# Compression weights, rotary embedding and the order of work in the attention stages of a two-block kernel

## The chip, the cores and the metric

One core of one Trainium2 chip runs the whole program. The metric is the device time of one execution in microseconds (us). All data are fp32. A product with a weight is done as three products of split halves: WH and XH are the rounded upper halves of weight and activation, WL and XL what is left. Products of activations with one another are plain fp32.

## The reference, cut to what matters

Two blocks run one after the other on a sequence of 256 rows of width 1024. The first has two layers (delta rule and HGRN2 mixers, each with a feed-forward). The second has the two attention layers that the change touches. Its first layer (stage `n` in the kernel) has 16 query heads over 4 key heads and three kinds of keys:

```python
q, kc, vc, ks, vs, kw, vw, gl = jnp.split(h @ w_in, split_idx, axis=-1)
q, ks, kw = rope(q, pos), rope(ks, pos), rope(kw, pos)   # x1*cos - x2*sin, x2*cos + x1*sin
kc_c = compress(kc, ...)    # windows of 32 rows + position, gelu(flat @ w1) @ w2
vc_c = compress(vc, ...)    # flat is 2048 long, w1 is 2048 x 256
kc_c = rope(kc_c, cmp_end)
out = gate0 * attend(q, kc_c, vc_c) + gate1 * attend(q, ks, vs) + gate2 * attend(q, kw, vw)
```

With 256 rows every block of 64 is selected and the window holds all rows, so both attentions are causal over all keys. The second layer (stage `s`) has 2 key heads, a band of 128 rows, a sink term, and rotary embedding of queries and keys.

## The kernel before, in words

Activations lie transposed, 128 features on the partitions by 256 rows. `plan` lists all weight chunks in order of use, 1 MB each (128x2048). SyncE's `load(i)` brings chunk i into one of three slots of `RAW` when the former chunk of the slot has been split. ScalarE's `chunk()` copies the next one to `WH`, VectorE's `chunk()` subtracts (`low`) into `WL`, both three slots deep, and TensorE's `feat` runs 48 products of 256 columns over it. Each engine has one queue, written out by hand and served in order; a wait stops all that is behind it. `ps` deals out 8 PSUM banks in turn; whoever takes a bank waits until it was emptied. A `fence` waits for all three engines to be through a stage.

Stage `n`, TensorE's order: chunks `kc`, `vc`, `k` 0, `k` 1; `cmp_in` moves the raw compressed keys and values to both halves of the partitions by products with constants loaded from `cd`; `hidden(n, hf)` multiplies the windows `cxv` with the four chunks of `cmp_w1`, which pass through the ring `RAW` unsplit (`as_is`) and give 60 output rows each; `rope_k` and `rope_q` swap halves of 32 features by products with constant matrices; `gl` are the gates; then the query chunks 0 to 3. After that come 16 units `u` (head pair `t_`, row half `j`). In a unit TensorE does `scores`, VectorE finds maxima (`tops`), ScalarE the exponentials (`soft`), VectorE scales (`weigh`), TensorE transposes (`turn`), ScalarE copies, TensorE multiplies with the values (`av`), two and three units behind the scores. The value chunks `v` 0 and 1 and the compressed attention (`cmp_scores`, `cmp_soft`, `cmp_turn`) stand among the first units. `project` closes the stage.

Stage `s` has chunks `kv`, `q` 0 to 3 and eight units of the same make-up, `q` 2 and 3 among them. In both, ScalarE copies a query chunk out of PSUM (`q raw`), TensorE swaps its halves, VectorE multiplies with cosine and sine and adds, 256 columns at a time:

```python
tt(tmp, ps[key][:, 256:512], SINq, ALU.mult, ...)
tt(Q[:, s], RAWQ[:, s], COSq, ALU.mult, ...)
tt(Q[:, s], Q[:, s], tmp, ALU.add, ...)
```

L407 and L410 are TensorE's helpers `mm` and `tr`, L1222, L1225 and L1265 ScalarE's, L1932 to L1944 VectorE's; L1798 is `soft` of stage `n`.

## Time and profile before

| | |
|---|---|
| median of 3 timed runs | 1591.09 us (1590.78 to 1593.4) |
| profiled execution, its own time | 1591.71 us |
| its span, first to last instruction | 1589.9 us |
| granted clock, mean | 0.994 |
| TensorE matmul busy | 97% |
| VectorE, ScalarE busy | 74%, 61% |
| read from memory | 243 MB |

A row of a timeline gives start and duration in us, then engine, line, operation, `out<-in`, for TensorE also stationary and moving shape; an fp32 product counts as two instructions. Neighbouring products overlap at their ends, so starts tell more than durations. In brackets stands how long the engine was idle before, and what ended that. The granted clock is 1.00 at 2.4 GHz and 0.50 at 1.2 GHz.

### The profile page before, as it was taken

What the parts mean: (1) busy time and instruction counts of PE and PEld (TensorE: products, weight loads), DVE (VectorE), ACT (ScalarE), POOL (GpSimd) and SP (SyncE); (2) the same over time, 40 slices, a digit from 0 to 9 for tenths busy, and PEclk for the clock granted to TensorE, in tenths of its full rate; (3) what the DMA queues carried; (4) which work ended last, traced back from release to release, by engine and by line L of the source; (5) the groups of instructions that cost most, each with busy time, mean ns of one, the idle gap of its engine ahead of it and who ended that gap; (6) DMA issues with size and microseconds to landing.
All of it is one profiled execution on the core that took longest, in us unless ns stands there. A gap on an engine that the chain in (4) does not pass through costs nothing.

```text
span 1589.9 us, 31250 instructions
## 1 busy us (share of the span) xinstructions
PE 1548.1 (97%) x13494; PEld 1460.2 (92%) x13494; DVE 1179.4 (74%) x1665; ACT 974.5 (61%) x1440; POOL 2.8 (0%) x10
## 2 busy tenths in 40 slices
PE   8999999999999999999999999989999998999998
PEld 7999999999989999999999887958999987799997
DVE  6899657777668799467777566866888677688864
ACT  7676864665547777665656451476777555677753
POOL 0000000000000000000000000000000000000000
PEclk9999999999999999999999999989999999999999
DMA  7523145555544321354655544501655543165551
GB/s 280 177 91 107 56 151 190 200 196 180 196 160 161 133 101 62 111 208 160 212 182 189 186 166 154 177 6 54 212 186 186 189 163 133 53 206 189 186 189 53
DMA packets 35849, 246.15 MB, mean 155 GB/s; under 512 B 4096, under 2 KB 4480, under 8 KB 6656
## 3 DMA queue, kind: packets, MB, share of 16 engines
q1 hardware_dynamic: 35712, 244.15, 44.5%
q8 instruction: 106, 1.74, 0.4%
q14 instruction: 31, 0.25, 0.0%
HBM read 243.09 MB, written 1.05 MB: 154 GB/s over the span
## 4 chain that ended last, share of the span: by engine, by line
PE 81%; DVE 12%; ACT 4%; DMA 1%; issue 1%; SPq 0%; DVEq 0%; ACTq 0%
PE PS L407 80%; DVE WL L1932 3%; DVE SB L1941 2%; DVE SB L1932 2%; ACT SB L1222 1%; ACT WH L1225 1%; DVE SA L1932 1%; DMA RAW<-w_in 1%; PE PS L410 1%; ACT SB L1225 1%; DVE SB L2200 1%; DVE SB L1936 0%; ACT SB L1798 0%; DVE SA L1941 0%; DVE SA L2102 0%
## 5 line engine op out<-in xcount | busy, mean ns | idle before, releaser
L407 PE MATMUL PS<-XH,WH 128*128 128x256 f32 (+1 forms) x2536 | 715.9, 282 | 11.5 <-DVE WL L1932 4.4
L407 PE MATMUL PS<-XL,WH 128*128 128x256 f32 (+1 forms) x2536 | 712.9, 281 | 0.0
L407 PE MATMUL PS<-XH,WL 128*128 128x256 f32 (+1 forms) x2536 | 712.6, 281 | 0.0
L1225 ACT CAST WH<-RAW 128x2048 fp32r<-128x2048 f32 (+1 forms) x229 | 427.0, 1865 | 369.9 <-PE PS L407 343.5
L1932 DVE TENSOR_TENSOR WL<-RAW,WH 128x2048 fp32r<-128x2048 f32 (+1 forms) x229 | 511.3, 2234 | 136.4 <-ACT WH L1225 132.3
L407 PEld LDWEIGHTS PS<-XH,WH 128*128 128x128 f32 (+1 forms) x2536 | 477.4, 188 | 18.6 <-issue 6.6
L407 PEld LDWEIGHTS PS<-XL,WH 128*128 128x128 f32 (+1 forms) x2536 | 475.4, 187 | 3.1 <-issue 2.4
L407 PEld LDWEIGHTS PS<-XH,WL 128*128 128x128 f32 (+1 forms) x2536 | 474.9, 187 | 0.4
L407 PE MATMUL PS<-INHL,WH 128*128 128x512 f32 (+1 forms) x1216 | 334.5, 344 | 1.2 <-DVE INHL L1932 1.2
L407 PE MATMUL PS<-INHL,WL 128*128 128x256 f32 x960 | 270.0, 281 | 0.0
L407 PEld LDWEIGHTS PS<-INHL,WH 128*128 128x128 f32 x1216 | 210.0, 188 | 29.2 <-ACT INHL L1225 1.5
L407 PEld LDWEIGHTS PS<-INHL,WL 128*128 128x128 f32 x960 | 181.1, 189 | 0.0
L1932 DVE TENSOR_TENSOR SB<-PS,SM 128x512 f32<-128x512 f32 (+2 forms) x109 | 74.5, 683 | 76.3 <-PE PS L407 71.2
L1932 DVE TENSOR_TENSOR SB<-SB 128x512 f32<-128x512 f32 (+2 forms) x160 | 108.2, 677 | 14.8 <-ACT SB L1222 11.3
L1941 DVE SCALAR_TENSOR_TENSOR SB<-SB,PR 128x254 f32<-128x254 f32 (+2 forms) x212 | 95.6, 491 | 15.0 <-ACT SB L1222 11.4
L1225 ACT COPY SB<-PS 128x512 f32<-128x512 f32 (+3 forms) x120 | 63.0, 542 | 64.2 <-PE PS L407 43.2
L1222 ACT ACTIVATE SB<-SB,PR 128x256 f32<-128x256 f32 x132 | 78.3, 593 | 0.0
L1222 ACT ACTIVATE SB<-SB 128x512 f32<-128x512 f32 (+3 forms) x103 | 65.8, 641 | 15.6 <-DVE SB L1932 8.4
L407 PE MATMUL PS<-SB 64*64 64x64 f32 (+2 forms) x1680 | 73.0, 227 | 1.0 <-DVE SB L2204 0.8
L407 PEld LDWEIGHTS PS<-SB 64*64 64x64 f32 (+1 forms) x1680 | 66.3, 140 | 4.6 <-DVE SB L2204 1.0
L1265 ACT ACTIVATE XH<-X,PR 128x256 fp32r<-128x256 f32 x64 | 28.7, 500 | 57.2 <-DVE X L1932 31.4
L407 PE MATMUL PS<-SA 128*64 128x64 f32 (+5 forms) x736 | 60.7, 282 | 1.2 <-DVE SA L1932 1.2
(145 smaller groups left out, 1307.6 us busy)
## 6 DMA issues: line engine op xcount, KB each, us to landing
RAW<-w_in SPq DMA_DIRECT2D x51, 1024.0 KB, 4.9
RAW<-w_up SPq DMA_DIRECT2D x44, 1024.0 KB, 4.8
RAW<-f_in SPq DMA_DIRECT2D x44, 1024.0 KB, 4.9
RAW<-w_down SPq DMA_DIRECT2D x22, 1024.0 KB, 4.9
RAW<-f_out SPq DMA_DIRECT2D x22, 1024.0 KB, 4.8
RAW<-a_w_in SPq DMA_DIRECT2D x10, 1024.0 KB, 4.9
RAW<-w_out SPq DMA_DIRECT2D x8, 1024.0 KB, 4.8
RAW<-w_bdn SPq DMA_DIRECT2D x4, 1024.0 KB, 4.8
```

The source lines that it names most:

```text
L407: return e.matmul(out, l, r, start=start, stop=stop, skip_group_check=True)
L410: return e.transpose(out, x, ident[0:k, 0:k])
L1222: e.activation(out, x, f, bias=bias, scale=scale).then_inc(*A.up(*key, of=of))
L1225: e.copy(out, x).then_inc(*A.up(*key, of=of))
L1265: e.mul(halves_of(st)[0][:, s], X[:, s], norm_gain(st, k)).then_inc(*A.up("x hi", st, k))
L1932: e.tensor_tensor(out, x, y, op).then_inc(*V.up(*key, of=of))
L1941: e.scalar_tensor_tensor(out=out, in0=x, scalar=s, in1=y, op0=op0, op1=op1).then_inc(*V.up(*key, of=of))
L2200: e.copy_predicated(out, m, data).then_inc(*V.up(*key, of=of))
```

## The change

The four chunks of `cmp_w1` leave the ring. Chunk 0 is loaded at entry 112 of the plan, in the second feed-forward, into free columns of `SB`, the others at entries 140 and 141 into `SA`, after the fence of stage `n`. `hidden()` now runs 32 products in pairs, keys' on output rows 0 to 59 and values' on 64 to 123 of one bank. `cmp_in` is done by VectorE alone, reading from the other half of the partitions, with a second copy of the positions turned by 64. For the rotary embedding VectorE multiplies PSUM with sine (`SN`) and cosine (`rope_in`), ScalarE copies `SN` by quarters of 32 partitions to its neighbour quarter (`turned_halves` into `TN`), and VectorE subtracts (`q_out`, `k_out`); ScalarE copies the finished keys to the other half of the partitions. Query chunk 3 of stage `n` stands between the scores of units 0 and 1, `cmp_turn` in unit 3, ScalarE's exponentials of units 1 and 2 before the values. VectorE splits the chunk `vc` before the last sums of squares, and `square_sum` stands at k = 6 of `vc` instead of 3.

```diff
-        for c in [4, 5, 6, 8, "w0", "w1", "w2", 10, "w3", 0, 1, 2, 3, 7, 9]:
...
+        for c in [4, 5, 6, 8, 10, 0, 1, 2, 3, 7, 9]:
+plan.append((a["a_w_gl"], 8 * 48) if c == 10 else (a["a_w_in"][c], 2048))
...
-        CD_LOADS = {141: "n", 193: "s"}
+        FIRST_CMP_LOAD, CMP_LOADS = 112, 140
...
+        SN = [SB[:, 12800:13312], SA[:, 8960:9472]]
+        TN = [SA[:, 10496:11008], SA[:, 8192:8704]]
...
+        KU = [SB[:, 8192:8704], SB[:, 8704:9216]]
...
+        CW = [SB[:, 10752:12800], SA[:, 0:2048], SA[:, 4096:6144], KK]
...
+        HID = [SB[64 * n:64 * n + 60, 11424:11680] for n in range(2)]
...
-def rope_tile(key, src, plain, rot, n=256):
...
-def rope_q(st, c):
...
-    def cmp_in(n, raw_, copied):
...
-    def hidden(n, hf):
...
+    def hidden():
+        p = bank(st, "hid")
+        for n in range(2):
+            w.wait_ge(*V["cx", st, n])
+        for hf in range(2):
+            for n in range(2):
+                w.wait_ge(*s_cw[2 * n + hf]["cw"])
+            for q in range(8):
+                for n in range(2):
+                    last = mm(p[64 * n:64 * n + 60, 0:256], cxv[n][:, 8 * hf + q, :], CW[2 * n + hf][:, q * 256:q * 256 + 256],
+                              hf == 0 and q == 0, hf == 1 and q == 7)
+        last.then_inc(*P.up("ps", st, "hid"))
+        ps.give(st, "hid")
...
-    def rope_k(n):
...
-    feat((st, "vc"), st=st, opens=st, at=3)
+    feat((st, "vc"), st=st, opens=st)
...
-    cmp_in(0, kc_raw, V["kc raw"])
...
-    cmp_in(1, vc_raw, V["vc raw"])
-    hidden(0, 0)
     rs_turned(st)
-    rope_k(0)
-    hidden(0, 1)
-    hidden(1, 0)
-    rope_k(1)
+    hidden()
     narrow((st, "gl"), 48, st)
-    hidden(1, 1)
     q_chunk(0)
...
-    rope_q(st, 1)
-    q_chunk(3)
-    rope_q(st, 2)
...
+        w.wait_ge(*V["rope q", st, t_ // 2])
+        for n in range(2):
+            w.wait_ge(*V["rope k", st, n])
+            w.wait_ge(*A["rope k", st, n])
...
+            if u == 0:
+                q_chunk(3)
             if 1 <= u < 3:
                 tokm((st, "v", u - 1), st)
                 ps.give(st, "v", u - 1)
-            if u == 0:
-                rope_q(st, 3)
             if u == 1:
                 cmp_scores()
-            if u == 4:
-                cmp_turn()
         if 0 <= u - 2 < 16:
             turn(u - 2)
+        if u == 3:
+            cmp_turn()
...
-            if t_ < 3:
-                rope_q(st, t_ + 1)
...
+def turned_halves(st, name, i, width=512):
+    w.wait_ge(*V[name + " in", st, i])
+    if name == "q":
+        waits(*([V["rope q", st, i - 2]] if i > 1 else [V["rope k", st, 0 if st == "s" else i]]))
+    for j in range(4):
+        cp(TN[i % 2][QUART[j], 0:width], SN[i % 2][QUART[j ^ 1], 0:width], name + " turned", st, i)
...
+    def both_halves(n):
+        w.wait_ge(*V["rope k", st, n])
+        for h in range(2):
+            cp(KKv[HALF[1 - h], h:4:2, n], KKv[HALF[h], h:4:2, n], "rope k", st, n)
+    chunk()
+    chunk()
+    chunk()
+    turned_halves(st, "k", 0)
+    turned_halves(st, "k", 1)
+    w.wait_ge(*P["ps", st, "hid"])
+    for n in range(2):
+        act(HID[n], ps[st, "hid"][64 * n:64 * n + 60, 0:256], ACT.Gelu_apprx_tanh, "hid", st, n, of=ps.out(st, "hid"))
...
-    for c in range(4):
...
+    chunk()
+    both_halves(0)
+    both_halves(1)
+    w.wait_ge(*P["ps", st, "glT"])
+    act(gl, v3(ps[st, "glT"][:, 0:96], 2), ACT.Exp, "gl exp", scale=-1.0, of=ps.out(st, "glT"))
+    chunk()
+    turned_halves(st, "q", 0)
+    chunk()
+    turned_halves(st, "q", 1)
+    chunk()
+    turned_halves(st, "q", 2)
...
+        if u == 1:
+            turned_halves(st, "q", 3)
+        if 1 <= u < 3:
+            soft(u)
+        if u == 1:
+            chunk()
+        if u == 2:
+            w.wait_ge(*V["pc in"])
+            o = PC.rearrange("p (h n) -> p h n", n=16)[:, :, 0:15]
+            act(o, o, ACT.Exp, "pc exp")
         if 1 <= u < 3:
             values(u - 1)
         if 0 <= u - 2 < 16:
             turn(u - 2)
-        if u < 16:
+        if u == 0 or 3 <= u < 16:
             soft(u)
         if u == 3:
-            w.wait_ge(*V["pc in"])
-            o = PC.rearrange("p (h n) -> p h n", n=16)[:, :, 0:15]
-            act(o, o, ACT.Exp, "pc exp")
-        if u == 4:
             w.wait_ge(*P["ps", st, "pct"])
...
-    def q_raw(c):
...
-    q_raw(0)
+    chunk()
+    turned_halves(st, "k", 0, 256)
     heads_kv()
     tables("exp_and_others")
-    q_raw(1)
+    w.wait_ge(*V["rope k", st, 0])
+    for h in range(2):
+        cp(KK[HALF[1 - h], h * 256:h * 256 + 256], KK[HALF[h], h * 256:h * 256 + 256], "rope k", st, 0)
+    turned_halves(st, "q", 0)
+    chunk()
+    turned_halves(st, "q", 1)
     A.note("fs", st)
...
+    if nxt == "n":
+        chunk()
     squares_x(2)
     squares_x(3)
-    chunk()
+    if nxt != "n":
+        chunk()
...
-def rope_q(st, c):
...
-def rope_k(bank, out, i, *key):
...
+def rope_in(st, name, i, x, out, cos, sin, of):
+    if name == "q":
+        waits(*([A["q turned", st, i - 2], V["rope q", st, i - 2]] if i > 1 else
+                [A["k turned", st, 0 if st == "s" else i]] if i == 0 or st == "n" else []))
+    n = x.shape[-1] // 256
+    x, sn = v3(x, n), v3(SN[i % 2][:, 0:256 * n], n)
+    tt(sn, x, sin.unsqueeze(1).to_broadcast([128, n, 256]), ALU.mult, name + " in", st, i, of=of)
+    tt(v3(out, n), x, cos.unsqueeze(1).to_broadcast([128, n, 256]), ALU.mult, name + " in", st, i, of=of)
+def q_in(st, c):
+    waits(P["ps", st, "q", c, 0], V["angles", st])
+    rope_in(st, "q", c, ps[st, "q", c, 0][:, :], RAWQ[:, c * 512:c * 512 + 512], COSq, SINq, ps.out(st, "q", c, 0))
+def q_out(st, c):
+    s = slice(c * 512, c * 512 + 512)
+    waits(A["q turned", st, c], V["q in", st, c])
+    tt(Q[:, s], RAWQ[:, s], TN[c % 2], ALU.subtract, "rope q", st, c)
...
-    chunk()
...
-    chunk()
     scaled(vc_raw, (st, "vc", 0), "vc raw")
+    chunk()
...
     def cmp_in(n):
-        pe = par("pe_k" if n == 0 else "pe_v", 0, 16).unsqueeze(2).to_broadcast([128, 16, 15])
...
         for g in range(4):
...
+            x = (kc_raw, vc_raw)[n][:, g // 2 * 256:g // 2 * 256 + 256].rearrange("p (i q) -> p q i", q=16)
+            src = HALF[g % 2]
+            for h in range(2):
+                pe = par(("pe_k", "pe_v")[n] + ("" if h == g % 2 else "_turned"), 0, 16).unsqueeze(2).to_broadcast([128, 16, 15])
+                tt(cxv[n][HALF[h], :, g * 15:g * 15 + 15], x[src, :, h:h + 15], pe[src], ALU.add, "cx", st, n)
...
-    def keys(n):
...
+    def k_in(n):
+        waits(P["ps", st, "k", n, 0], V["angles", st])
+        rope_in(st, "k", n, ps[st, "k", n, 0][:, :], KU[n], COSr, SINr, ps.out(st, "k", n, 0))
+    def k_out(n):
+        waits(A["k turned", st, n], V["k in", st, n])
+        for h in range(2):
+            tt(KKv[HALF[h], h:4:2, n], v3(KU[n], 2)[HALF[h]], v3(TN[n], 2)[HALF[h]], ALU.subtract, "rope k", st, n)
     w.wait_ge(*V["angles", st])
-    chunk()
     cmp_in(0)
-    chunk()
     cmp_in(1)
+    k_in(0)
+    k_in(1)
+    chunk(2)
+    e.memset(PC, 0.0).then_inc(*V.up("PC 0"))
+    turn_rs(st, 1.0)
+    w.wait_ge(*P["ps", st, "hid"])
+    k_out(0)
+    k_out(1)
+    w.wait_ge(*P["ps", st, "gl"])
+    tt(glT, ps[st, "gl"][0:48, 0:256], rs[0:48, :], ALU.mult, "gl", st, of=ps.out(st, "gl"))
     chunk()
     w.wait_ge(*A["r1"])
     scale_x("fin1", "final_norm", r1, X)
-    turn_rs(st, 1.0)
-    keys(0)
-    chunk(2)
-    keys(1)
-    w.wait_ge(*V["rope k", 1, 3])
-    e.memset(PC, 0.0).then_inc(*V.up("PC 0"))
-    chunk()
-    w.wait_ge(*P["ps", st, "gl"])
-    tt(glT, ps[st, "gl"][0:48, 0:256], rs[0:48, :], ALU.mult, "gl", st, of=ps.out(st, "gl"))
-    chunk()
-    chunk()
+    q_in(st, 0)
...
+    q_out(st, 0)
+    q_in(st, 1)
...
-    w.wait_ge(*V["rope k", 1, 3])
-    rope_q(st, 0)
...
+    q_out(st, 1)
+    q_in(st, 2)
...
-    rope_q(st, 1)
-    chunk()
-    rope_q(st, 2)
+    chunk()
+    q_out(st, 2)
...
+        if u < 16:
+            tops(u)
+        if u == 0:
+            q_in(st, 3)
+        if u == 1:
+            q_out(st, 3)
         if 1 <= u < 3:
             chunk()
-        if u == 1:
-            rope_q(st, 3)
-        if u < 16:
-            tops(u)
-        if 2 <= u < 4:
-            cmp_soft(u - 2)
+        if u == 2:
+            cmp_soft(0)
         if 0 <= u - 1 < 16:
             weigh(u - 1)
+        if u == 2:
+            cmp_soft(1)
...
-    waits(V["angles", st])
-    for g in range(2):
-        rope_k((st, "rope k", g), KK[:, g * 256:g * 256 + 256], g, "rope ks", g)
-    chunk()
-    w.wait_ge(*V["rope ks", 1])
-    rope_q(st, 0)
+    waits(V["angles", st], A["kv"])
+    rope_in(st, "k", 0, kv[:, 0:256], KU[0][:, 0:256], COSr, SINr, None)
+    waits(A["k turned", st, 0], V["k in", st, 0])
+    for h in range(2):
+        tt(KK[HALF[h], h * 256:h * 256 + 256], KU[0][HALF[h], 0:256], TN[0][HALF[h], 0:256], ALU.subtract, "rope k", st, 0)
+    q_in(st, 0)
+    chunk()
+    q_in(st, 1)
+    q_out(st, 0)
...
-            rope_q(st, t_ + 1)
+            q_out(st, t_ + 1)
+        if t_ < 2:
+            q_in(st, t_ + 2)
...
-    if i in CD_LOADS:
-        st = CD_LOADS[i]
-        for s in fence("f0", st):
+    if i == FIRST_CMP_LOAD:
+        for s in fence("f0", "f1"):
             w.wait_ge(*s)
-        e.dma_start(CD, a["cd"]).then_inc(*s_cd.up(st))
-        if st == "n":
-            e.dma_start(W2, a["cmp_w2"]).then_inc(*s_w2.up("w2"))
-            e.dma_start(MV, a["mv"]).then_inc(*s_mv.up("mv"))
+        e.dma_start(CW[0], a["cmp_w1"][0]).then_inc(*s_cw[0].up("cw"))
+    if i == CMP_LOADS:
+        for s in fence("f0", "n"):
+            w.wait_ge(*s)
+        e.dma_start(CW[2], a["cmp_w1"][2]).then_inc(*s_cw[2].up("cw"))
+        e.dma_start(CW[1], a["cmp_w1"][1]).then_inc(*s_cw[1].up("cw"))
+    if i == CMP_LOADS + 1:
+        e.dma_start(CW[3], a["cmp_w1"][3]).then_inc(*s_cw[3].up("cw"))
+        e.dma_start(W2, a["cmp_w2"]).then_inc(*s_w2.up("w2"))
+        e.dma_start(MV, a["mv"]).then_inc(*s_mv.up("mv"))
```

## Rows read from the trace of the kernel before

**Rows 1.** The page: busy time by engine, and two groups of instructions.
```profile
PE 1548.1 (97%) x13494; PEld 1460.2 (92%) x13494; DVE 1179.4 (74%) x1665; ACT 974.5 (61%) x1440; POOL 2.8 (0%) x10
...
L1932 DVE TENSOR_TENSOR WL<-RAW,WH 128x2048 fp32r<-128x2048 f32 (+1 forms) x229 | 511.3, 2234 | 136.4 <-ACT WH L1225 132.3
...
L1932 DVE TENSOR_TENSOR SB<-PS,SM 128x512 f32<-128x512 f32 (+2 forms) x109 | 74.5, 683 | 76.3 <-PE PS L407 71.2
```

**Rows 2.** Windows: us, busy (count) by engine, granted clock, DMA share, GB/s.
```profile
937.60:1051.80 114.20, 104.96 (x728) 89.20 (x726) 75.40 (x152) 41.48 (x78) 0.53 (x2) 0.96 0.41 147
1051.80:1088.60 36.80, 35.17 (x302) 23.12 (x302) 29.15 (x101) 30.44 (x114) 0.00 (x0) 1.00 0.01 1
1299.20:1351.10 51.90, 45.85 (x355) 40.38 (x353) 43.05 (x105) 30.40 (x69) 0.00 (x0) 0.97 0.38 128
```

**Rows 3.** Waits of TensorE, 925 to 1100: us in total, times, longest.
```profile
PE PS L410 <- DVE SB L1932: 3.7, 1, 3.7
PE PS L407 <- DVE WL L1932: 2.0, 1, 2.0
PE PS L407 <- ACT SB L1225: 1.1, 2, 0.8
PE PS L410 <- ACT SB L1222: 0.9, 1, 0.9
```

**Rows 4.** TensorE's timeline: start, us, tiles, shapes, count, idle before and releaser.
```profile
954.49 0.47 PE L407 MATMUL PS<-XH,WH 128*128 128x256 f32 x1
...
960.34 1.89 PE L407 MATMUL PS<-SB,SA 128*128 128x256 f32 x8
962.16 3.66 PE L407 MATMUL PS<-RAW,SA 128*60 128x256 f32 x16
...
965.98 3.72 PE L407 MATMUL PS<-SB,SA 128*128 128x256 f32 x16
...
1001.27 1.05 PE L407 MATMUL PS<-SA,SB 128*128 128x128 f32 x8
...
1014.57 1.02 PE L407 MATMUL PS<-SB,C 128*128 128x256 f32 x4
...
1046.23 2.31 PE L410 MATMUL PS<-C,SB 128*128 128x128 f32 x8 [3.69 <-DVE SB L1932]
...
1056.55 1.09 PE L407 MATMUL PS<-SB,SA 128*64 128x128 f32 x16
1057.57 1.13 PE L407 MATMUL PS<-SA 64*128 64x512 f32 x4
...
1313.39 1.89 PE L407 MATMUL PS<-SB,SA 128*128 128x256 f32 x8
...
1322.75 0.93 PE L407 MATMUL PS<-SA 64*128 64x128 f32 x8 [0.62 <-DVE SA L1932]
...
1346.87 0.87 PE L410 MATMUL PS<-C,SB 128*128 128x128 f32 x6 [3.17 <-DVE SB L1936]
```

**Rows 5.** Groups by form, 930 to 1095: busy us, mean ns, idle before.
```profile
L407 PEld LDWEIGHTS PS<-RAW,SA 128*60 128x60 f32 x64 | 8.3, 133 | 5.7 <-issue 0.9
```

**Rows 6.** ScalarE's timeline.
```profile
1040.18 1.10 ACT L1225 COPY SB<-PS 128x512 f32<-128x512 f32 x2
```

**Rows 7.** VectorE's timeline.
```profile
934.73 2.81 DVE L1932 TENSOR_TENSOR SB<-SB 128x512 f32<-128x512 f32 x4
...
953.65 3.47 DVE L1932 TENSOR_TENSOR SA<-PS,PR 64x240 f32<-64x240 f32 x8 [1.99 <-PE PS L407]
```

**Rows 8.** Short windows, columns as in rows 2.
```profile
932.00:940.00 8.00, 5.99 (x51) 5.78 (x50) 7.22 (x12) 6.73 (x10) 0.00 (x0) 1.00 0.01 2
942.00:948.00 6.00, 6.00 (x46) 5.79 (x45) 2.02 (x6) 3.32 (x6) 0.53 (x2) 1.00 1.01 414
1041.00:1051.00 10.00, 6.10 (x34) 3.79 (x30) 5.62 (x19) 4.97 (x20) 0.00 (x0) 0.50 0.01 2
...
1348.00:1351.00 3.00, 3.00 (x17) 1.69 (x16) 2.09 (x10) 2.29 (x11) 0.00 (x0) 0.50 0.00 0
```

More of the change, by code:

```diff
@@ L162, in program @@
         s_mv = line("s_mv_loaded", 16)
-        s_w2, s_cd, s_out = line("s_w2_loaded", 16), line("s_cd_loaded", 16), line("s_out_stored", 16)
+        s_cw = [line(f"s_cw_loaded{i}", 16) for i in range(4)]
+        s_w2, s_out = line("s_w2_loaded", 16), line("s_out_stored", 16)
         def par(name, i=0, n=1):
@@ L197, in program @@
         COS, SIN = C[:, CN_COS:CN_COS + 256], C[:, CN_SIN:CN_SIN + 256]
-        plan, as_is = [], set()
+        plan = []
         def mix_plan(l):
@@ L237, in program @@
         ffn_plan(a["f2_in1"], a["f2_out1"])
-        split = [i for i in range(len(plan)) if i not in as_is]
-        nth = {i: n for n, i in enumerate(split)}
         MIXERS = (0, 68)
-        CD_LOADS = {141: "n", 193: "s"}
+        FIRST_CMP_LOAD, CMP_LOADS = 112, 140
         slot, slot_former, last_in = [], [], [None] * NRAW
@@ L369, in program @@
         kcr, KCc, tmpc = SB[:, 10720:10784], SB[:, 10784:10848], SB[:, 10848:10912]
-        HID = [SB[0:60, 11424 + 256 * n:11680 + 256 * n] for n in range(2)]
+        HID = [SB[64 * n:64 * n + 60, 11424:11680] for n in range(2)]
         KC = SB[:, 1024:1152]
@@ L902, in ffn @@
                 down(st, nxt)
-            def rope_tile(key, src, plain, rot, n=256):
-                p = bank(*key)
-                if plain is not None:
-                    mm(p[:, 0:n], plain, src, True, True)
-                mm(p[:, 256:256 + n], rot, src, True, True).then_inc(*P.up("ps", *key))
-                ps.give(*key)
-            def rope_q(st, c):
-                w.wait_ge(*A["q raw", st, c])
-                for i in (2 * c, 2 * c + 1):
-                    rope_tile((st, "rope q", i), RAWQ[:, i * 256:i * 256 + 256], None, cn("ROT"))
@@ L916, in nsa @@
             def nsa():
                 st = "n"
-                def cmp_in(n, raw_, copied):
-                    w.wait_ge(*copied)
-                    w.wait_ge(*s_cd["n"])
-                    for g in range(4):
-                        p = bank(st, "cx", n, g)
-                        mm(p[:, 0:256], (d0, d1)[g % 2], raw_[:, (g // 2) * 256:(g // 2) * 256 + 256], True, True) \
-                            .then_inc(*P.up("ps", st, "cx", n, g))
-                        ps.give(st, "cx", n, g)
@@ L928, in hidden @@
-                def hidden(n, hf):
-                    i = next(use)
-                    w.wait_ge(*s_raw[slot[i]]["raw", i])
-                    w.wait_ge(*V["cx", st, n])
-                    p = ps[st, "hid", n]
-                    for q in range(8):
-                        last = mm(p[0:60, 0:256], cxv[n][:, 8 * hf + q, :], raw(i)[:, q * 256:q * 256 + 256],
-                                  hf == 0 and q == 0, hf == 1 and q == 7)
-                    last.then_inc(*P.up("ps", st, "hid", n, hf))
-                    P.note("w", i)
-                    if hf:
-                        ps.give(st, "hid", n)
+                def hidden():
[11 more added lines that the diff above has]
+                    ps.give(st, "hid")
@@ L943, in hidden_turn @@
                     w.wait_ge(*A["hid", st, n])
+                    r = slice(64 * n, 64 * n + 60)
                     for hd in range(2):
-                        last = tr(p[:, hd * 60:hd * 60 + 60], HID[n][:, hd * 128:hd * 128 + 128], k=60)
+                        last = e.transpose(p[:, hd * 60:hd * 60 + 60], HID[n][:, hd * 128:hd * 128 + 128], ident[r, r])
                     last.then_inc(*P.up("ps", st, "hidT", n))
                     ps.give(st, "hidT", n)
-                def rope_k(n):
-                    kr = (ks_raw, kw_raw)[n]
-                    w.wait_ge(*A["k raw", n])
-                    for g in range(4):
-                        rope_tile((st, "rope k", n, g), kr[:, (g // 2) * 256:(g // 2) * 256 + 256],
-                                  (d0, d1)[g % 2], (dr0, dr1)[g % 2])
                 def q_chunk(c):
@@ L1148, in scores @@
                 def scores(t_):
[L1149 to L1150 removed]
+                    w.wait_ge(*V["rope q", st, t_ // 2])
+                    w.wait_ge(*V["rope k", st, 0])
+                    w.wait_ge(*A["rope k", st, 0])
                     g = t_ // 4
@@ L2746, in swa @@
                 turn_rs(st, 1.0)
-                waits(V["angles", st])
-                for g in range(2):
-                    rope_k((st, "rope k", g), KK[:, g * 256:g * 256 + 256], g, "rope ks", g)
+                waits(V["angles", st], A["kv"])
[4 more added lines that the diff above has]
+                q_in(st, 0)
                 chunk()
-                w.wait_ge(*V["rope ks", 1])
-                rope_q(st, 0)
+                q_in(st, 1)
+                q_out(st, 0)
                 V.note("fs", st)
@@ L2944, in constants @@
     put("ROT", rot)
-    cd = np.concatenate([(s == (64 * g + (p % 64 + r) % 64)[None, :]) for r in (0, 32) for g in range(2)], axis=1)
     inv = f(10000.0) ** (-np.arange(32, dtype=f) / f(32))
```

98 lines of the change are left out of this document (17 added, 81 removed).

## The prediction

> **What bounds the kernel now.** I read the page first: the TensorE row and the chain of work that ended last. TensorE is busy 97% of the span [rows 1], so only what TensorE no longer has to do, or no longer waits for, can move the end. The change touches two stretches, so I next asked for the windows of the first attention (end of the `kc` chunk at 937.6 us to the scores of unit 5 at 1051.8) and of the second (1299.2 to 1351.1) [rows 2]. They hold 9.2 and 6.1 us of TensorE idleness, at a granted clock of 0.96 and 0.97. The middle row of that group, the steady units between them, is 36.8 us long and the change leaves it alone. TensorE's list of waits says what the idleness is [rows 3]; its timeline prices single steps [rows 4]; one row by form has the weight loads of the hidden layers [rows 5]; the timelines of ScalarE and VectorE give the prices of what takes their place [rows 6, 7]; short windows show the clock around idle spots and the speed of the transfers [rows 8].
>
> The profiled execution took 1591.71 us (span 1589.9), the median of the three timed runs is 1591.09; I sum against the first and take off 0.6 us.
>
> **Steps that leave TensorE in the first attention.** `cmp_in` issues 4 fp32 products of 256 columns, twice: the row of one set is 1.89 us, and the next step starts 1.82 us after it (1.5 after the other set): 3.4 us. `rope_k` issues 8 such products, twice: 3.72 us a set, 7.3 in all. `rope_q` issues 2 products, four times: 1.02 us a pair with its tail, 3.5 in all. Together 14.2 us [rows 4].
>
> **The hidden layers in two column groups.** The same 32 products stand in 4 sets of 8 at 3.66 us [rows 4], 14.5 us. Paired on columns 0 to 63 and 64 to 127, a pair could take the time of one (7.3 us) or of two (14.5). The nearest rows: the value products of an odd unit are 8 fp32 products of 128 columns, alternating between the two column halves, 1.02 us from their start to the next step's; the 4 products of 128 columns that use the whole width take 1.05 us [rows 4], about 0.13 against 0.25 us each. That is a ratio of 0.52 to 0.6; I take 0.55: 7.9 us, a gain of 6.6.
>
> The Trainium skill (TensorE: Matmul & The Clock Gate, section "Part 3: Packing small matmuls") says that a weight load overlaps a matmul in flight only when the row group differs. Here both halves of a pair use all 128 rows, so by that rule the pairs would run one after another and the gain would be nil; the value products just named use all rows too and the trace doesn't agree. I keep it as a rival.
>
> **Waits that go.** Idle 2.0 us before the first product of `vc`: VectorE adds four tiles of squares (2.81 us) ahead of the low halves it waits for [rows 3, 7]. With the chunk moved ahead of those sums, its subtraction (2.23 us, [rows 1]) starts at 934.7 and ends at 936.9, before `kc` ends. What is late next is the chunk of `k` 0: 939.8 to 942.0, needed at 944.8, and the sums are needed for `sq`, now at k = 6 of `vc` (941.9) and done at 939.8. No cost. Idle 3.7 us before the transpose of the compressed weights, and 1.1 and 0.9 around the first units [rows 3]; with 1.5 in smaller ones that have no row here 7.2. They go because the last query chunk (5.7 to 5.9 us of dense products, as from 954.49 to 960.34 [rows 4]) stands between the scores of units 0 and 1, and the transposes stand in unit 3 behind a softmax that ScalarE now does ahead of the values. Sum of waits 9.2. After the long one TensorE ran at a granted 0.50 (1.2 GHz) for the step of 2.31 us and what follows until 1051 [rows 4, 8]; the five steps from 1046.2 to 1051.8 take 2.5 us longer than the same steps at 2.4 GHz. This goes too.
>
> **What comes in.** I laid the four queues out, each operation with its row, from 937.6 on.
> - VectorE: `cmp_in` is 16 additions of 64x240. The same ones out of PSUM take 3.47 us per 8 [rows 7]; out of SBUF I know no row, so 5.3 (the pace of 0.33 us of a plain 256-column operation) to 6.9 us. They start at 949.9, after the two scalings, and end between 955.2 and 956.8. TensorE wants them at 956.4, when `k` 1 is done: 0 to 0.5 us of idleness.
> - The compression weights: 1 MB is in long before (it goes out in the second feed-forward; the ring's chunk behind it lands its 2.6 us later and is still two chunks, over 11 us, ahead of its products), 3 MB go out at 939.8 behind the fence that the old small loads had, with 0.2 + 0.5 MB of small ones and then the ring's next chunk. The transfers reach 414 GB/s while queued [rows 8], so the last quarter lands near 951, the chunk of `q` 0 near 954, that of `q` 1 near 957. They are cast at 954 and 957 and wanted at 967 and 974: hidden, with 10 us in hand. SyncE waits at that fence where it waited for the same operations before.
> - ScalarE: each query chunk gets 4 copies of 32x512 instead of one of 128x512, which costs 0.5 to 0.6 us (two in 1.10) [rows 6]; copies of a quarter of the partitions are as long in columns, so 1.9 us against 0.5, 2.3 at most by that row; with a quarter of the partitions in each they could also cost less. Two sets for the keys and 4 copies that fill the other half of the keys are new, 5.8 us. They replace two copies (1.1 us) and lie between 958 and 971, while TensorE is in the hidden layers, gates and `q` 0; the keys are wanted at 987. Behind them on ScalarE wait the two gelus and the cast of `q` 2, which end at 965.5 and 969.3 and are wanted at 973 and 981.
> - VectorE: a query chunk is 3 operations of 128x512 (0.68 us a row, 0.60 apart [rows 1]), 1.9 us instead of six of 256 columns at 2.3; keys the same way, 5.4 instead of 10.5 us. It comes out lighter.
> With these, TensorE's order runs: hidden layers 956.8 to 964.7, `gl` to 967.4, `q` 0 to 973, `q` 1 973.9 to 979.6, `q` 2 to 986.5, scores 0 at 987, `q` 3 to 993, scores 1, `v` 0 to 999.9, compressed scores to 1003.4, scores 2, `v` 1 to 1010.1, scores 3 at 1010.9, transposes of unit 1 (they wait some 0.9 us for the bank of `v` 1) and of the compressed weights to 1014.4, scores 5 at 1018.5. Before it is 1051.8: 33.3 us. The sum of parts says 14.2 + 6.6 + 9.2 + 2.5 - 1.3 of new stalls = 31.2. I take 32, range 28 to 34. From there each two units cost the 5.9 us they cost now.
>
> **The second attention.** TensorE loses the key rotation (4 of the 8 products in the row at 1313.39, beside the transposes: 1.75 us) and four query pairs (3.5 us) [rows 4]. But the keys now go through VectorE, ScalarE, VectorE, ScalarE with nothing of TensorE's between `q` 1 and scores 0. VectorE has angles and the low halves of a chunk until 1314.6, the key products until 1315.4, ScalarE's four copies until 1317.0, VectorE's subtraction and the products of `q` 0 until 1319.1, another chunk until 1321.3, products of `q` 1 to 1322.6, subtraction for `q` 0 to 1323.2. Scores 0 start at 1323.3, where they start at 1322.75 now [rows 4], and TensorE, done with `q` 1 at 1319.1, idles 3.8 us: the 5 us taken off are given back there. The later stall of 3.2 us before the transposes of unit 1 [rows 4] shrinks, since VectorE no longer has six rotary operations ahead of weighing unit 1: scores 4 end at 1346.2 instead of 1351.1, 4.9 us earlier.
>
> What does the idle 3.8 us do to the clock? The 2.0 us ahead of `vc` left it at 1.00, the 3.2 us ahead of unit 1's transposes were followed by a granted 0.50 from 1348 to 1351 [rows 8], with 1.7 us of work lost before it rose again. I count one such stretch: 4.9 - 1.7 = 3.2, taken as 3, range -1 to 5. The Trainium skill (TensorE: Matmul & The Clock Gate, section "HAM oscillation") warns that gaps between bursts of matmuls bring the half clock back. The trace agrees.
>
> **Sum:** 1591.7 - 32 - 3 = 1556.7 in the profiled execution, 1556.0 as median. The table of the page and everything outside the two stretches stay.
>
> **Rivals.**
> - Column groups take turns. The gain of 6.6 us falls away: 1562.6. For it: the 64 weight loads take 0.133 us each, 8.3 in all [rows 5], and they would have to overlap too. Against it: the value products.
> - The new carriers are late. Place: units 0 to 2, where ScalarE has the copies of `q` 3, softmax of unit 1, two casts and the values in a row, and VectorE waits for the first cast before it weighs unit 0. If each quarter copy costs 0.8 rather than 0.48 us and the additions from SBUF are slower than from PSUM, the stalls grow by 2 us at the hidden layers, 4 in the units and one more stretch at 1.2 GHz in each attention, 2 x 1.7: 9.4 us, 1565.4. For it: VectorE and ScalarE are the releasers of every wait on the list [rows 3]. Against it: each has several us in hand in my layout.
> - Slower than before: the clock. With 21 us of products gone and a thinner mix, TensorE could be granted 1.2 GHz through both attentions. Some 116 us of its work remain from 937.6 to the end of the units; each us of work done at 0.50 costs a us. It turns into a loss from 35 us of such work on, and all of it would give 1672. Against it: the trace shows the low level for 10 us here and 3 there, and 1.00 in the steady units, where nothing is dense [rows 2, 8].
> - Better than forecast: no stall in units 1 to 3 and no low clock in the second attention, 33.3 + 4.9: 1553.
>
> **How the numbers follow.** Forecast as it stands (1551 to 1560, the better case among it) 0.66; column groups in turn 0.12; late carriers 0.18; the clock 0.02; something within 0.2% of before 0.02. A measurement of this kernel tells 0.2% (3.2 us) from no change. So faster 0.96, same 0.02, slower 0.02. The range goes from 1550 (better case with 3 us of free transitions between kinds of product) to 1568 (late carriers together with a part of the column groups).
>
> **What would show it.** Right: no rows of rotary or compression input on TensorE; the hidden layers' products in about 8 us; no wait before `vc`; scores 5 about 33 us earlier relative to `kc`; in the second attention a new wait of 3 to 4 us before scores 0 with VectorE's rotary subtraction as releaser. Wrong: hidden layers at 14 us, a wait there for a transfer, a granted clock of 0.5 in units, or steady units longer than 5.9 us a pair.

## The result and the profile after

The changed kernel takes 1570.97 us (median of 4 runs, 1570.26 to 1572.08), the kernel before on the same chip 1592.24 (1590.78 to 1593.56). The ratio is 0.9865, with a 95% interval of 0.9851 to 0.9879: faster by 21.3 us, where 35 were forecast, and 3 us above the top of the range.

The page first; VectorE's subtractions [rows 1] keep their 2.23 us and TensorE's share goes up:

```profile
PE 1531.1 (98%) x13406; PEld 1450.6 (92%) x13406; DVE 1174.1 (75%) x1623; ACT 999.6 (64%) x1480; POOL 2.8 (0%) x10
...
L1900 DVE TENSOR_TENSOR WL<-RAW,WH 128x2048 fp32r<-128x2048 f32 (+1 forms) x229 | 511.4, 2234 | 133.9 <-ACT WH L1180 129.8
```

Then windows of the changed kernel. The first three answer to [rows 2] (end of `kc` to scores 5, the steady units, the second attention over the same length); the last three are stretches at a low clock. Columns as there.

```profile
943.75:1031.97 88.22, 84.68 (x663) 75.58 (x661) 71.73 (x126) 55.94 (x100) 0.54 (x2) 0.94 0.48 176
1031.97:1068.77 36.80, 35.14 (x302) 23.08 (x302) 29.16 (x101) 30.47 (x114) 0.00 (x0) 1.00 0.01 2
1281.04:1332.94 51.90, 43.44 (x356) 39.08 (x354) 42.57 (x100) 42.80 (x94) 0.00 (x0) 0.97 0.35 122
965.00:969.00 4.00, 3.45 (x19) 2.17 (x21) 3.97 (x6) 2.37 (x5) 0.00 (x0) 0.57 0.01 2
1012.95:1019.65 6.70, 6.70 (x31) 5.64 (x31) 4.85 (x12) 1.82 (x9) 0.00 (x0) 0.50 0.48 157
1306.30:1309.70 3.40, 3.40 (x18) 3.40 (x18) 0.79 (x4) 2.42 (x4) 0.00 (x0) 0.52 0.38 161
```

The first stretch fell from 114.2 to 88.2 us, not to 80.9 as laid out, and runs for some 10 us at about half the clock. The steady units are what they were.

TensorE's waits in the changed kernel, 930 to 1040 and then 1280 to 1350 (answering to [rows 3]):

```profile
PE PS L405 <- DVE SA L1900: 2.5, 1, 2.5
PE PS L408 <- ACT SA L1745: 0.6, 1, 0.6
PE PS L405 <- ACT SB L1180: 0.5, 1, 0.5
```
```profile
PE PS L408 <- DVE SB L1904: 7.6, 7, 1.9
PE PS L405 <- DVE SA L1900: 3.7, 1, 3.7
PE PS L405 <- DVE XL L1909: 1.2, 1, 1.2
```

Its timeline: first product of `kc`, the hidden layers with the wait ahead of them, first product of the gates, scores of unit 5:

```profile
938.06 0.28 PE L405 MATMUL PS<-XH,WH 128*128 128x256 f32 x1
...
965.55 0.65 PE L405 MATMUL PS<-SB,SA 128*60 128x256 f32 x1 [2.49 <-DVE SA L1900]
...
970.29 3.83 PE L405 MATMUL PS<-SA 128*60 128x256 f32 x33
...
974.06 0.32 PE L405 MATMUL PS<-XH,WH 128*48 128x256 f32 x1
...
1031.97 1.13 PE L405 MATMUL PS<-SA 64*128 64x512 f32 x4
```

`kc` starts at 938.1. In the kernel before it starts at 931.97: 6.1 us are lost ahead of everything that the change was meant to touch, with no wait and no low clock there. The dense products themselves are slower. Groups of TensorE from 300 to 400 us, in the first feed-forward, where both kernels run without a gap; first the kernel before, then the changed one:

```profile
L407 PE MATMUL PS<-XL,WH 128*128 128x256 f32 x284 | 79.8, 281 | 0.0
L407 PE MATMUL PS<-XH,WL 128*128 128x256 f32 x283 | 79.5, 281 | 0.0
L407 PE MATMUL PS<-XH,WH 128*128 128x256 f32 x284 | 79.0, 278 | 0.0
```
```profile
L405 PE MATMUL PS<-XH,WH 128*128 128x256 f32 x281 | 79.3, 282 | 0.0
L405 PE MATMUL PS<-XH,WL 128*128 128x256 f32 x280 | 79.0, 282 | 0.0
L405 PE MATMUL PS<-XL,WH 128*128 128x256 f32 x280 | 78.5, 280 | 0.0
```

851 products against 841 in the same 100 us. The third feed-forward has 1020 such products in a row; its first one and the first of the down projection behind them, before and after:

```profile
1117.83 0.47 PE L407 MATMUL PS<-XH,WH 128*128 128x256 f32 x1
...
1238.16 0.40 PE L407 MATMUL PS<-INHL,WH 128*128 128x512 f32 x1
```
```profile
1098.20 0.47 PE L405 MATMUL PS<-XH,WH 128*128 128x256 f32 x1
...
1220.03 0.39 PE L405 MATMUL PS<-INHL,WH 128*128 128x512 f32 x1
```

120.33 us against 121.83, or 118.0 against 119.4 ns each; this measure is called the pace below. The span's 20.1 us add up from starts in the two timelines: -6.1 to the start of `kc`, +25.9 to scores 5 (119.8 us before, 93.9 now), -1.7 and -1.7 in the dense stretches of the last two feed-forwards, +3.6 in the second attention (71.3 to 67.6 us from the first product of `kv` to the output projection).

### The profile page after: what moved, and what is told of

Same layout as the page of the kernel before. It is cut to its first block, busy times and chain, and to the rows that moved or that the text cites. A ratio compares the mean times of both kernels' runs of the same rounds, so it can differ in the third digit from the quotient of the medians.

```text
span 1569.8 us, 31057 instructions
## 1 busy us (share of the span) xinstructions
PE 1531.1 (98%) x13406; PEld 1450.6 (92%) x13406; DVE 1174.1 (75%) x1623; ACT 999.6 (64%) x1480; POOL 2.8 (0%) x10
## 4 chain that ended last, share of the span: by engine, by line
PE 80%; DVE 12%; ACT 5%; issue 1%; DMA 1%; SPq 0%; DVEq 0%; ACTq 0%
PE PS L405 80%; DVE WL L1900 3%; DVE SB L1909 2%; DVE SB L1900 2%; DVE SA L1900 2%; ACT SB L1177 1%; ACT WH L1180 1%; DMA RAW<-w_in 1%; ACT SB L1180 1%; DVE SB L2166 1%; PE PS L408 1%; DVE SB L1904 0%; ACT SB L1837 0%; DVE SA L1909 0%; DVE SA L2068 0%
## 5 line engine op out<-in xcount | busy, mean ns | idle before, releaser
L405 PE MATMUL PS<-XH,WH 128*128 128x256 f32 (+1 forms) x2536 | 724.8, 286 | 9.9 <-DVE WL L1900 3.6
L1180 ACT COPY SB<-PS 128x512 f32<-128x512 f32 (+3 forms) x110 | 57.0, 540 | 41.0 <-PE PS L405 31.5
L405 PE MATMUL PS<-SA 128*64 128x64 f32 (+6 forms) x784 | 68.5, 288 | 4.3 <-DVE SA L1900 4.3
```

The costliest lines, as they stand in the source:

```text
L405: return e.matmul(out, l, r, start=start, stop=stop, skip_group_check=True)
L1180: e.copy(out, x).then_inc(*A.up(*key, of=of))
```

## The experiments

Each kernel ran beside the kernel before on the same chip, whose median was 1592.3 to 1593.6 us there; the ratios are against that. Each pace and each trace is that of one profiled execution.

**Why are the dense products slower?** The change has two more tables of positions in the tensor `PR`:

```diff
-                    ("sinks", 16), ("pe_k", 16), ("pe_v", 16)]:
+                    ("sinks", 16), ("pe_k", 16), ("pe_v", 16),
+                    ("pe_k_turned", 16), ("pe_v_turned", 16)]:
```

32 columns are 128 bytes of each partition, and `XL`, `X`, `SB`, `SA` and the rest lie behind `PR`. By the addresses in the programs `XL` starts 32 bytes past a multiple of 256 before, 160 now; `XH` at 0 and `WH` and `WL` at 128 in both. The first kernel is the one before with 32 unused columns there:

```diff
         PR = sb("PR", P_W)
+        sb("gap", 32)
```

> The kernel before, with 32 unused columns (128 bytes of each partition) between the tensor PR and XL, so that XL and all behind it lie where the changed kernel has them. Nothing else differs. Placement theory: the three products of each dense step (XH by WH, XL by WH, XH by WL) go from 117.7 to 119.3 ns each, the stretch from 1090.4 to 1238.2 us grows from 147.8 to 149.4 us, the first product of kc starts 6.1 us later, and the whole is 10 us slower, 1602. Rival (the drift comes from other parts of the change: its instructions, its early load): 1592, period 117.7 ns.

1603.2 us, ratio 1.0064 (1.0051 to 1.0077): 10.3 us slower, `kc` at 937.9, and the pace is the changed kernel's, 121.83 us:

```profile
1128.31 0.47 PE L408 MATMUL PS<-XH,WH 128*128 128x256 f32 x1
...
1250.14 0.39 PE L408 MATMUL PS<-INHL,WH 128*128 128x512 f32 x1
```

The other way round, the changed kernel with the two tables behind everything else (`PT = sb("PT", 32)` as last tensor):

> The changed kernel with the two new tables of 16 columns in a tensor of their own behind all others, with a small load of their own, so that XL and all behind it lie where the kernel before has them. Placement theory: the period goes back to 117.7 ns and the time from 1571.0 to 1560.5 us. Rival (instructions or the early load): 1571, period 119.3 ns.

1562.6 us, ratio 0.9811 (0.9798 to 0.9824), `kc` at 931.8, pace 118.0 ns. That is 8.4 us faster than the changed kernel; 1.7 of the 10 went into more time at the low clock (table below).

Which tensor is it? The kernel before with only `XL` in the changed place, all behind it moved by a full 256 bytes; then with `XL` left and the rest moved by 128:

```diff
+        sb("gap0", 32)                  # first kernel only
         XL = sb("XL", 2048, R)
+        sb("gap1", 32)
```

> The kernel before with XL moved by 128 bytes (160 past a multiple of 256 instead of 32) and all that lies behind it by 256, so that only XL changes its place within 256 bytes. If XL's own place sets the pace: 119.4 ns a product in the two long stretches of 1020 products (121.8 us each instead of 120.3) and 1603 us, as when all was moved by 128 bytes. If it is what lies behind XL: 118.0 ns, 120.3 us and 1592.5.

> The kernel before with XL in its place and all that lies behind it moved by 128 bytes. If XL's own place sets the pace: 118.0 ns, 120.3 us for 1020 products and 1592.5 us. If it is what lies behind: 119.4 ns, 121.8 us and 1603. If both have a part, something between in both runs.

The first took 1601.1 us, ratio 1.0043 (1.0027 to 1.0058), pace 121.84 us; the second 1593.2, ratio 0.9997 (0.9987 to 1.0006), pace 120.34 us. Their rows:

```profile
1122.75 0.47 PE L409 MATMUL PS<-XH,WH 128*128 128x256 f32 x1
...
1244.59 0.39 PE L409 MATMUL PS<-INHL,WH 128*128 128x512 f32 x1
```
```profile
1120.03 0.47 PE L408 MATMUL PS<-XH,WH 128*128 128x256 f32 x1
...
1240.37 0.40 PE L408 MATMUL PS<-INHL,WH 128*128 128x512 f32 x1
```

So in these stretches the place of `XL`, the moving half of one product in three, sets the pace, and what lies behind it doesn't. All five traces with `XL` at 32 have 120.3 us in all four feed-forwards, all eight with `XL` at 160 have 121.8. The time is lost at one place of the three: averaged over the starts of the third feed-forward, the product of `XL` with `WH` starts 116.2 ns behind that of `XH` with `WH` in the kernel before and 119.7 in the changed one; the other two intervals grow by 0.1 and 0.7.

For the whole kernel the split is less clean. `kc` starts at 936.5 with `XL` alone moved (4.5 us later) and at 932.3 with the rest alone (0.3 later), against 6 with both, and the medians are 7.5, -0.4 and 10.3 us above the kernel before: a part of the loss outside these stretches comes only when both move, or by the clock. The Trainium skill (SBUF — State Buffer, section "Who interferes with whom") gives TensorE two read ports of its own, one for the moving operand and one for weight loads, and names the port pair that VectorE shares with GpSimd as the only place of contention. It has no part for the place of an operand; these runs show that there is one.

Other places were looked at, with `PR` behind `XL` (`XH`, gap, `XL`, `PR`), so that the place of the rest differs too (it begins 160, 32, 96 and 128 bytes past a multiple of 256 in the four):

> The changed kernel with XL directly behind XH, 8192 bytes of a partition away (before: 11552, changed: 11680), and PR behind XL; the rest lies as in the changed kernel. If the distance between XH and XL is what counts and a whole multiple of 256 bytes is best, the period comes down to between 115.5 (that of the down stages) and 117.7 ns: 1542 to 1561 us. If only the place that the kernel before has is good: 119.3 ns and 1571. If what counts lies behind XL (X, SB, SA): also 1571.

> The changed kernel with 128 unused bytes ahead of XH, XL directly behind it, then PR: XH and XL both begin 128 bytes past a multiple of 256, as the weights' halves WH and WL do. With XL directly behind XH, both at a multiple of 256, the period was 118.9 ns. If only the distance between XH and XL counts: 118.9 ns again and 1566.7 us. If the place against that of the weights counts: another period, between 115.5 (1545 us) and 120.5 ns (1577).

> The kernel with both repairs, XH unmoved, XL 64 bytes past a multiple of 256 instead of 32 (PR behind it). Measured so far with XH in that place: XL at 0: 118.9 ns a product, at 32: 118.0, at 160: 119.4. One ns on each of some 7,800 products is 7.8 us. If the period follows the distance evenly (lowest near 32 to 64): 118 ns and 1556. If it depends on more than that, it can be anything from 115.5 (1536) to 120 ns (1571).

> As the run before, with XL 96 bytes past a multiple of 256. If the period rises evenly from 118.0 ns at 32 to 119.4 at 160: 118.7 ns and 1561 us. If 96 is 32 once more (places 64 bytes apart alike): 118.0 ns and 1556.

| kernel | XH, XL past 256 | 1020 products, third and fourth feed-forward, us | time, us |
|---|---|---|---|
| before | 0, 32 | 120.3, 120.3 | 1592.2 |
| changed | 0, 160 | 121.8, 121.8 | 1571.0 |
| XL next to XH | 0, 0 | 121.2, 121.2 | 1566.7 |
| both at 128 | 128, 128 | 122.6, 122.6 | 1574.4 |
| XL at 64 (with both repairs below) | 0, 64 | 123.7, 120.3 | 1571.3 (one run) |
| XL at 96 (with both repairs) | 0, 96 | 119.2, 119.2 | 1558.0 (one run) |

With the same distance between the two, 0 and 128 differ, so it isn't the distance alone. In the kernel with `XL` at 64 two feed-forwards of the same make have two paces, so it isn't these two addresses alone either. None of the rules that I wrote down beforehand holds; what else enters is open, and whether these kernels would show the same paces in another execution wasn't measured.

**What do the column groups bring?** The changed kernel with `n` outside and `hf`, `q` inside in `hidden()`:

> The changed kernel with the 64 products of the hidden layers in another order: all 32 of the keys (columns 0 to 63), then all 32 of the values (columns 64 to 127), instead of alternating. In the changed kernel they take 8.5 us from 965.55, 1.6 of it by a granted clock of 0.50, so 6.9 at full clock. If the gain comes from alternating between the two column halves, they take 14 us or more and the kernel 7 us longer: 1578. If it comes from something else, the earlier weights or the one bank: 8.5 us and 1571.

```profile
966.01 3.63 PE L405 MATMUL PS<-SB,SA 128*60 128x256 f32 x16 [2.48 <-DVE SA L1900]
969.70 9.50 PE L405 MATMUL PS<-SA 128*60 128x256 f32 x47
979.12 0.32 PE L405 MATMUL PS<-XH,WH 128*48 128x256 f32 x1
```

13.1 us for 32 products, 0.41 us each, against 8.5 in pairs, of which 1.6 are the low clock: 6.9 us, 0.43 us a pair (7.05 us at full clock in the kernel with the gates first, below). A pair costs about what one product costs. In the kernel before the 32 products took 14.5 us, so some 1.4 us of the gain doesn't come from the pairs. By the rule of the Trainium skill that the prediction cites (TensorE: Matmul & The Clock Gate, section "Part 3: Packing small matmuls"), as it was read there, the pairs would have taken turns; this trace doesn't agree. The time was 1576.2 us, ratio 0.9897 (0.9883 to 0.9912): 5.2 us more in the median, 3.5 in the profiled spans, instead of 7. The products cost 6.2 us more, but this kernel loses 3.4 us less by the clock in the first attention.

**Where do the wait of 2.5 us and the low clock come from?** VectorE and ScalarE in the changed kernel:

```profile
955.88 9.57 DVE L1900 TENSOR_TENSOR SA<-SB,PR 64x240 f32<-64x240 f32 x16
965.48 1.29 DVE L1900 TENSOR_TENSOR SB<-PS,SB 128x512 f32<-128x512 f32 x2
```
```profile
966.81 2.54 ACT L1180 COPY SA<-SB 32x512 f32<-32x512 f32 x4 [1.55 <-DVE SB L1900]
```

The additions cost 0.60 us each, not 0.33 to 0.43. They read every 16th value. The next kernel reads neighbours instead; it adds up other values than the reference does and only prices the step:

```diff
-...rearrange("p (i q) -> p q i", q=16)
+...rearrange("p (q i) -> p q i", q=16)
```

> The changed kernel, in which the 16 additions for the hidden layers read their 16 groups of 15 values in the order in which they lie, not every 16th value (the compressed keys and values are then computed from other positions than the reference's; the work is the same). The additions took 0.60 us each in the changed kernel and 0.43 out of PSUM, with the same steps, in the kernel before. If the step of 64 bytes between the values is what costs out of SBUF: 0.33 to 0.43 us each, 16 in 5.3 to 6.9 us as predicted, no wait before the hidden layers, and 1566 to 1569 us. If it is the source (SBUF against PSUM) or the shift between partition halves: 0.60 us each and 1571.

```profile
956.15 6.93 DVE L1900 TENSOR_TENSOR SA<-SB,PR 64x240 f32<-64x240 f32 x16
```

0.43 us each, no wait, the clock at 1.00 through the first attention, and 1564.9 us (one run). So the step of 64 bytes costs 0.17 us an operation out of SBUF; out of PSUM, in the kernel before, the additions with that same step took 0.43 too [rows 7]. The Trainium skill (SBUF — State Buffer, section "Door 1: The DMA port swizzle (why `[64,N]` ≈ `[32,N]`)") says that SBUF is read in lines of 16 bytes and that each access to a new line costs extra, which agrees for SBUF. It gives PSUM lines of 8 bytes; the 0.43 us out of PSUM show no such cost for VectorE.

Same wait, another cure, which leaves the result as it is: the gates' chunk in front of it on TensorE.

```diff
-                hidden()
                 narrow((st, "gl"), 48, st)
+                hidden()
```

> The changed kernel with the gates' chunk (24 products, 3 us) ahead of the hidden layers on TensorE instead of behind them. Theory: the 2.5 us in which TensorE waits for the 16 additions are filled, and the 3.2 us at a granted clock of 0.50 behind that wait go too, since they follow from it: 2.5 + 1.6 = 4.1 us faster than the changed kernel, 1567. Rival (the low clock comes from the thin matmuls there, not from the wait): 2.5 us, 1568.5. Rival (what comes behind is late on ScalarE and VectorE, so that the wait only moves): 1571.

1566.3 us, ratio 0.9832 (0.9818 to 0.9845), 4.7 us faster. The wait is gone, and the hidden layers run at full clock:

```profile
965.80:972.90 7.10, 7.10 (x66) 4.38 (x64) 7.04 (x8) 4.93 (x8) 0.00 (x0) 1.00 0.24 60
```

The stretch at 0.50 around the compressed scores (1013 to 1020 in the changed kernel) went too, which I had not expected, and 3.4 us more were lost in the second attention. The time lost is 1 less the granted clock, summed over windows of 1 us; idle time at the low clock counts too, so the work lost can be less:

| kernel | wait before hidden layers | lost in first, second attention, us |
|---|---|---|
| changed | 2.5 | 5.1, 1.7 |
| tables behind | 2.6 | 3.4, 5.1 |
| XL next to XH | 2.6 | 3.4, 1.7 |
| both at 128 | 2.4 | 5.1, 1.7 |
| hidden layers serial | 2.5 | 1.7, 1.7 |
| no early load | 3.4 | 5.1, 1.7 |
| second attention, `q` 2 first | 2.5 | 5.1, 3.4 |
| gates first | none | 0, 5.1 |
| plain reads | none | 0, 1.7 |
| both repairs | none | 0, 3.4 |
| both, other order on VectorE | none | 0, 3.4 |
| XL at 64 | none | 1.7, 1.7 |
| XL at 96 | none | 0, 3.4 |
| XL at 96, rest at 160 | none | 3.4, 1.7 |

The kernel before loses 5.1 and 3.4. All seven with the wait lose 1.7 or more in the first attention; of the seven without, five lose nothing there. In six of the seven the low clock stands in the hidden layers, right behind the wait. In the seventh, with the hidden layers serial, the wait is as long and they run at full clock; its low stretch comes 40 us later:

```profile
966.00:979.10 13.10, 13.09 (x64) 8.04 (x64) 7.32 (x8) 4.93 (x8) 0.00 (x0) 1.00 0.44 161
```

The second attention, which most of these edits don't touch, gives 1.7, 3.4 or 5.1. On this count the low clock goes with the wait, but the wait neither brings it always nor is it needed: the loss also shifts by a few us with edits far away. What sets it stays open.

**The early load.** The changed kernel with chunk 0 of the compression weights loaded at entry 140 with the others:

> The changed kernel with its first megabyte of compression weights loaded together with the other three, ahead of the ring's chunk for query 1, instead of in the second feed-forward. By the forecast the early load costs nothing and 1 MB more in the queue (2.5 us at 414 GB/s) has cover: 1571. Rival: ScalarE already waits for the landing of the chunk of query 0 (6.2 us before 960.9), and its casts stand ahead of its copies for the keys: up to 2.5 us more, 1573.5. If the early load disturbed the feed-forward: faster than 1571.

```profile
PE PS L405 <- DVE SA L1900: 3.4, 1, 3.4
```

1572.8 us, ratio 0.9864 (0.9849 to 0.9880). In the trace the wait before the hidden layers grows by 0.9 us; in time the two can't be told apart. That the load costs nothing where it is, the first experiment shows: `kc` starts at 937.9 without it and at 938.1 with it.

**The second attention.** Does filling the 3.7 us before scores 0 help? TensorE's part of the edit; on VectorE the low halves for chunk 2 move ahead with it:

```diff
+                q_chunk(2)
                 masked(0)
                 for t_ in range(8 + 3):
                     if t_ < 8:
                         scores(t_)
-                        if t_ < 2:
-                            q_chunk(t_ + 2)
+                        if t_ < 1:
+                            q_chunk(3)
```

> The changed kernel with the second attention's query chunk 2 ahead of the scores of pair 0 on TensorE, and VectorE's low halves for it ahead of the rotation of the keys, where VectorE waits 1.8 us for ScalarE. Theory: the wait of 3.7 us before scores 0 goes and with it the stretch at 0.50 behind it (1.7 us lost); scores 0 come 1.6 us later, but VectorE, which bounds the pairs, has one chunk less among them: 3.5 to 5.4 us faster than the changed kernel, 1565.5 to 1567.5. Rival: VectorE's chain sets the end whatever TensorE's order is, and the wait comes back before the transposes: 1571.

```profile
PE PS L408 <- DVE SB L1905: 10.2, 6, 5.9
```

1570.8 us, ratio 0.9858 (0.9839 to 0.9878): no gain that can be measured. The wait before scores 0 is gone, and one of 5.9 us stands before the transposes of pair 0. From the first product of `kv` to the output projection the trace has 66.8 us against 67.6, although 1.7 us more are lost at the low clock. That VectorE's chain sets the end is what the expectation offered for this outcome; the next section has a kernel that speaks against it.

**Together.** Tables behind and gates first; then with another order on VectorE in the second attention (low halves for `q` 2 and `q` 3 earlier, `weigh` ahead of the rotation); then, without that order, with `XL` at 96:

> Both repairs that gained alone: the tables behind all others (1562.6 us, 8.4 less than the changed kernel) and the gates ahead of the hidden layers (1566.3, 4.7 less). If they add up: 1557.9. The time lost at a granted clock of 0.50 in the two attentions differed between them without a cause in either: 6.8 us in the changed kernel, 8.5 with the tables behind, 5.1 with the gates first. If each run of the kernel is only a draw of that: 1557.9 less or more 3.4; at no loss at all it would be 1550.

> The kernel with both repairs (1555.6 us), and in the second attention another order on VectorE alone: low halves of query chunk 2 ahead of the rotation of the keys, those of chunk 3 ahead of the maxima of pair 0, the weighing of a pair directly behind the maxima of the next, the low halves of the output projection behind it. TensorE's order is unchanged. If VectorE's chain bounds the pairs: the idle 1.8 and 3.7 us on VectorE are used, the waits before the transposes of pairs 0 and 1 (1.5 and 1.9 us) shrink, and the stretch ends 2 to 4 us earlier: 1552 to 1554, less or more 1.7 by the clock. If ScalarE bounds it or the waits only move: 1555.6.

> Both repairs, XL 96 bytes past a multiple of 256 and all behind it where the changed kernel has it. With XL at 96 and the rest 96 further on, 1020 products took 119.2 us (116.9 ns) in the last two feed-forwards but the down stages 61.5 us instead of 61.0 or less. If the down stages depend on the place of their own operands behind XL and the rest on XL: 119.2 us for 1020 products and down stages as in the changed kernel, 1551 to 1555. If the place of the rest decides the pace of all: 121.8 us and 1566.

1555.6 us, ratio 0.9770 (0.9755 to 0.9785); 1556.9, 0.9781 (0.9763 to 0.9799), so VectorE's new order brings nothing that can be measured: by the expectation, ScalarE bounds the stretch or the waits only move, and which of them is open; and 1553.8, 0.9749 (0.9734 to 0.9763), the lowest median: 17 us ahead of the changed kernel. Its interval overlaps that of the two repairs, so the last 2 us aren't shown to be a gain. Its third feed-forward has the best pace, 119.2 us, its fourth only 120.3. The kernel with `XL` at 96 from the table above has 119.2 in both and differs in the place of the rest (128 instead of 160):

```profile
1086.07 0.47 PE L409 MATMUL PS<-XH,WH 128*128 128x256 f32 x1
...
1205.26 0.39 PE L409 MATMUL PS<-INHL,WH 128*128 128x512 f32 x1
...
1361.29 0.47 PE L409 MATMUL PS<-XH,WH 128*128 128x256 f32 x1
...
1481.61 0.40 PE L409 MATMUL PS<-INHL,WH 128*128 128x512 f32 x1
```

## Why the prediction missed

The span shrank by 20.1 us where 35 were summed, 14.9 less: 9.4 outside the two stretches and 6.1 in the first attention (25.9 instead of 32), less 0.6 in the second (3.6 instead of 3).

- **"Everything outside the two stretches stays"**: this step failed, by 9.4 us (6.1 + 1.7 + 1.7, rounded). It was a term put at nothing without a reason. I read the two new tables as an operand of VectorE and never asked what lies behind them. With it right, the forecast is 1565.4, inside the range.
- **Work that leaves TensorE, and the column groups**: 23.3 us forecast with the clock's 2.5, so 20.8 of work. TensorE's busy time in the stretch fell from 104.96 to 84.68; less 2.5 and 5.1 of slow clock that is 102.5 to 79.6, 22.9. Better by 2.1 although the pace took 0.7; 1.0 is the hidden layers (6.9 instead of 7.9 at full clock), the other 1.8 I did not trace. The 2.5 for the low clock of the kernel before is itself low: 6.1 us of its work ran at 0.50 up to 1051 [rows 8], a loss of 3.05, and with that the untraced part is 0.5 us smaller.
- **The clock in the first attention**: forecast to vanish, +2.5. It costs about 5.1 us of work now, so the sum is 5.1 too high.
- **Waits**: the forecast had 9.2 gone and 1.3 new, so 7.9. Idle time fell from 9.2 to 3.5, 5.7: 2.2 short. The additions start at 955.9, which is where the layout had them (949.9) plus the 6.1 us of drift; but they take 9.6 us instead of 5.3 to 6.9. I had a plain addition's row for them and their own row out of PSUM, and no row for this step out of SBUF. 31.2 + 2.1 - 5.1 - 2.2 = 26.0, as measured; 32 was taken.
- **ScalarE's quarter copies**: 2.54 us for four, above my 1.9 and the bound of 2.3. In the first attention TensorE waits for ScalarE 0.6 and 0.5 us, not visibly for these copies.
- **No wait before `vc`, steady units, loads**: right.
- **Second attention**: the wait before scores 0 forecast at 3.8 is 3.7, one low stretch of 1.7 forecast, one found; 3.6 us gained against 3. The sum is right in part by luck: scores 4 come only 2.1 us earlier (from 50.3 to 48.2 us behind the first product), not 3.2. Behind them the kernel before had a second low stretch, which the forecast didn't look at; it cost 1.7 us and is gone in the changed kernel. In the kernel before:

```profile
1365.30:1368.70 3.40, 3.40 (x19) 2.36 (x18) 1.46 (x7) 1.33 (x3) 0.00 (x0) 0.54 0.02 5
```

- **Rivals**: column groups in turn is refuted (13.1 us one by one, 6.9 in pairs). Late carriers, 1565.4, had the additions out of SBUF and the low clock among its causes and 9.4 us for them; the two attentions together are 5.4 short of the forecast, and that its 1565.4 lies near the measured time is chance. The stalls in the units that it feared are not there. The mechanism that took the most was no rival at all.

## What to carry to other kernels

A new column in a table moves every tensor behind it; if the spans between landmarks change where nothing was edited, count the products in an equal stretch of both traces before looking for waits, and put additions to the layout behind the tensors that TensorE streams. A wait of TensorE can cost more than its own length, because a stretch at the low clock often follows it: here a small independent chunk in front of a wait of 2.5 us brought 4.7 us. A gap on TensorE can also be filled without gaining anything, when the wait only moves behind it: look at the length of the whole stretch, not at the gap.
